# The first tap of a short convolution on ScalarE instead of GpSimd, in a hybrid attention and convolution block

## The edit

In both stages ScalarE writes tap 0, by an activation with Copy and a scale for each partition, in place of GpSimd's tensor_scalar. Beside the last head it does so in the step of the conv unit's cx product, ahead of that step's exp. In the mixing pass the two taps of quad q-1 stand behind all four PSUM copies of quad q, ahead of the copy of P1 of quad q+1. GpSimd keeps the two-column "head" and "carry" copies, the high product z, and y.

```diff
         for q in range(NQ):
             self.act_quad(E, q)
+            if q:
+                self.act_tap0_of(E, q - 1)
...
     def act_conv(self, E, t, n):
         c, m = divmod(n, 3)
+        if m == 1:
+            self.act_tap0(E, c)
         if m:
             return
...
+    def act_tap0(self, E, c):
+        E.wait_ge(self.sem('head'), c + 1)
+        self.wait_free(E, ('cx', 0, c))
+        if c >= 2:
+            self.wait_free(E, ('cb', 0, c - 2))
+        E.activation(out=self.ub[c % 2], in_=self.z[:, 0:512], func=AF.Copy,
+                     scale=self.convw[:, c * 3:c * 3 + 1]).then_inc(self.sem('tap0'), 1)
+
+    def act_tap0_of(self, E, q):
+        if q % 3 == 2:
+            return
+        v = self.vq(q)
+        for e in (1, 0):
+            c, n, z = 2 * (v % 4) + e, 2 * v + 1 - e, self.zz[e]
+            E.wait_ge(self.sem('zh' if e else 'zl'), v + 1)
+            E.wait_ge(self.sem('head'), n + 9)
+            if n >= 6:
+                E.wait_ge(self.sem('y'), 4 * ((n - 6) // 4 + 1))
+            if n == 4:
+                E.wait_ge(self.sem('oT'), 32)
+            E.activation(out=self.us[n % 6], in_=z[:, 0:512], func=AF.Copy,
+                         scale=self.convw[:, c * 3:c * 3 + 1]).then_inc(self.sem('tap0'), 1)
...
     def pool_z(self, E, q):
...
             E.wait_ge(sem('head'), n + 9)
-            if n >= 6:
-                E.wait_ge(sem('y'), 4 * ((n - 6) // 4 + 1))
-            if n == 4:
-                E.wait_ge(sem('oT'), 32)
-            E.tensor_scalar(out=self.us[n % 6], in0=z[:, 0:512], scalar1=self.convw[:, c * 3:c * 3 + 1], scalar2=0.0,
-                            op0=ALU.mult, op1=ALU.add).then_inc(sem('tap0'), 1)
             E.tensor_copy(out=self.carry[c], in_=z[:, 512:514]).then_inc(sem('carry'), 1)
...
     def pool_conv(self, E, c):
...
         self.wait_free(E, ('cx', 0, c))
-        if c >= 2:
-            self.wait_free(E, ('cb', 0, c - 2))
-        E.wait_ge(sem('head'), c + 1)
-        E.tensor_scalar(out=u, in0=z[:, 0:512], scalar1=self.convw[:, c * 3:c * 3 + 1], scalar2=0.0, op0=ALU.mult,
-                        op1=ALU.add).then_inc(sem('tap0'), 1)
         E.tensor_copy(out=cr, in_=z[:, 512:514]).then_inc(sem('carry'), 1)
```

More of the change, by code:

```diff
@@ L2010, in pool_conv @@
         sem = self.sem
-        z, u, cr = self.z, self.ub[c % 2], self.carry[c]
+        z, cr = self.z, self.carry[c]
         if c == 0:
```

## What the kernel has to compute

```python
h = rmsnorm(x, g_norm_mix) * (1.0 + scale1) + shift1
q, k, v, cb, cc, cx, g_a, g_b = jnp.split(h @ w_in, split_pts, axis=-1)
# mixer A: dilated window attention of 12 heads, merged -> y_attn
# mixer B: short gated convolution, CONV_K = 3, 1024 channels, 4096 positions
u = causal_short_conv(cc * cx, conv_w)        # depthwise: three taps, w (3, C)
y_conv = (cb * u) @ w_branch_conv
merged = sigmoid(g_a + ba) * y_attn + sigmoid(g_b + bb) * y_conv
x = x + gate1 * (merged @ w_out)
# then: a squared-ReLU MLP and a last norm
```

## The kernel as it stood

| what | value |
|---|---|
| time, median of 3 runs | 2284.35 us (2284.04 to 2284.85) |
| the profiled execution's own time | 2283.59 us |
| its span, slowest core (all 8: 2275.0 to 2282.0) | 2282.0 us |
| TensorE matmul busy | 2203.7 us (97%) |
| VectorE busy | 1489.3 us (65%) |
| ScalarE busy | 1054.1 us (46%) |
| GpSimd busy | 823.4 us (36%) |

### Its profile

The page is one execution under the profiler, slowest core; times in us unless marked ns, Lnnn a source line. Parts: engine busy times, 40 slices in busy tenths (PEclk is TensorE's granted clock), DMA queues, the critical chain, the costliest instruction groups (busy, mean ns, idle before and its releaser), DMA issues.

```text
span 2282.0 us, 42858 instructions; the slowest of 8 cores (2275.0 to 2282.0 us)
## 1 busy us (share of the span) xinstructions
PE 2203.7 (97%) x13324; PEld 1276.7 (56%) x13324; DVE 1489.3 (65%) x2098; ACT 1054.1 (46%) x1871; POOL 823.4 (36%) x905
## 2 busy tenths in 40 slices
PE   4989999999998999999999999999999999999998
PEld 3545555555554888886666666644444444444443
DVE  4654256776777788887666666687666675565564
ACT  2552254656563433344444455478877871111111
POOL 0011197747532577764111111200000123444443
PEclk9999999999999999999999999999999999999999
DMA  9978546568867568648555554656656556444442
GB/s 260 257 230 239 152 153 188 141 163 220 217 157 196 175 153 155 144 150 266 178 178 167 171 185 153 210 192 171 159 132 166 172 176 214 177 167 184 167 165 111
DMA packets 127588, 411.59 MB, mean 180 GB/s; under 512 B 11268, under 2 KB 61572, under 8 KB 107400
## 3 DMA queue, kind: packets, MB, share of 16 engines
q1 hardware_dynamic: 104472, 315.51, 42.5%
q0 software_dynamic: 21168, 90.19, 17.9%
q10 hardware_dynamic: 1728, 3.15, 0.4%
HBM read 311.29 MB, written 154.14 MB: 204 GB/s over the span
## 4 chain that ended last, share of the span: by engine, by line
PE 87%; DMA 6%; DVE 3%; issue 2%; ACT 1%; POOL 1%; SPq 0%; DVEq 0%; ACTq 0%; POOLq 0%
PE ps L515 19%; PE ps L614 16%; PE ps L640 16%; PE ps L380 13%; PE ps L253 6%; PE ps L532 5%; PE ps L573 4%; DMA big<-x 3%; PE ps L539 2%; PE ps L447 1%; DMA big<-wmix 1%; DMA big<-hTd 1%; PE ps L406 1%; PE ps L421 1%; PE ps L586 1%
## 5 line engine op out<-in xcount | busy, mean ns | idle before, releaser
L515 PE MATMUL ps<-big 128*128 128x256 bf16 x4144 | 463.4, 273 | 6.5 <-DVE big L1157 4.5
L515 PEld LDWEIGHTS ps<-big 128*128 128x128 bf16 x4144 | 403.0, 98 | 66.7 <-issue 13.7
L614 PE MATMUL ps<-big 128*128 128x512 bf16 x1792 | 388.4, 379 | 3.7 <-DVE big L1610 1.5
L640 PE MATMUL ps<-big 128*128 128x512 bf16 x1792 | 387.4, 379 | 2.7 <-ACT big L730 1.6
L380 PE MATMUL ps<-big 128*128 128x512 bf16 x1536 | 361.4, 380 | 0.0
L614 PEld LDWEIGHTS ps<-big 128*128 128x128 bf16 x1792 | 174.6, 98 | 216.4 <-issue 7.7
L640 PEld LDWEIGHTS ps<-big 128*128 128x128 bf16 x1792 | 175.1, 98 | 214.8 <-issue 4.1
L380 PEld LDWEIGHTS ps<-big 128*128 128x128 bf16 x1536 | 143.3, 98 | 145.0 <-issue 3.5
L2036 POOL TENSOR_TENSOR big<-big 128x512 bf16<-128x512 f32 x64 | 85.1, 1330 | 348.9 <-DVE big L1215 348.6
L1355 DVE TENSOR_TENSOR big<-ps,big 128x384 f32<-128x384 f32 (+1 forms) x192 | 121.2, 632 | 135.3 <-PE ps L408 135.1
L253 PE MATMUL ps<-big 128*128 128x512 bf16 x768 | 174.3, 384 | 11.7 <-DVE big L1315 6.7
(11 more groups left out here) (187 smaller groups left out, 3264.0 us busy)
## 6 DMA issues: line engine op xcount, KB each, us to landing
big<-x SPq DMA_DIRECT2D x64, 512.0 KB, 7.4
fd<-big SPq DMA_DIRECT2D x128, 256.0 KB, 3.0
big<-fd SPq DMA_DIRECT2D x32, 1024.0 KB, 8.1
big<-wsd SPq DMA_DIRECT2D x34, 896.0 KB, 8.0
big<-hsd SPq DMA_DIRECT2D x14, 1792.0 KB, 11.7
big<-w_ada SPq DMA_DIRECT2D x24, 1024.0 KB, 9.2
wsd<-big POOLq DMA_DIRECT2D x20, 1024.0 KB, 10.4
x1s<-big SPq DMA_DIRECT2D x32, 512.0 KB, 4.0
```

What stands on the lines that cost most here:

```text
L515: mm = E.matmul(self.psf(b)[:, s * 256:(s + 1) * 256], lhsT=self.ws[tiles[s]][:, wi, k, :], rhs=h[:, hi, k, :], start=first and s == 0 and ...
L614: mm = E.matmul(self.psf(b), lhsT=self.w1t[q][:, wi, k, c * 128:(c + 1) * 128], rhs=h[hi][:, k, :], start=first and k == 0, stop=k == 3, s ...
L640: mm = E.matmul(self.psf(b), lhsT=rows[:, j, :], rhs=self.w2t[q][:, c, wi, :], start=first and j == 0, stop=j == 15, skip_group_check=True)
```

## Expected

The prediction took TensorE to bound the mixing pass. About 1.1 us of stall in each of 14 groups gave +15 us, less 3 us for VectorE waits and the last head: +12 us, 2296 us, range 2286 to 2306.

## Measured

The edit cost 1.2% of the run time.

The changed kernel is slower: the ratio to before is 1.0124, with a 95% interval of 1.0083 to 1.0164; the median of its six executions is 2320.91 us against 2284.19. Slow executions, in which the cores of one die show a clearly lower granted clock (here 2499.0 and 2701.62 us, at 0.81 to 0.91), count in every median of this document and in no ratio.

A forecast was written before the change was run, and what follows sets the result against it.

The forecast's parts named there:

- this chain: Mixing pass, second z quad: taps wait for GpSimd's high z and delay the P1 copy, so TensorE stalls 0.8 us before P6.
- the stall per group of three quads: Mixing pass: TensorE loses about 1.1 us in each of 14 groups of three quads, +15 us.
- about no stall: Mixing pass, one quad before the second z quad: the taps also push the P1 copy, with about no stall there.
- what the delay does to z: VectorE's P2 add and taps, then GpSimd's next z, come up to 0.9 us later; less contention returns perhaps 0.5 us.
- The credit for what goes away: Mixing pass and last head: 3 us taken back for lighter VectorE waits and the last head, the head under 1 us.
- The way to the other side: Mixing pass: without 56 tensor_scalars z is early enough, VectorE's taps speed up, 4.2 us of waits go: about 2281 us.

## Afterwards

### Why the direction was right and the size was not

**The main cause.** ScalarE executes in order, and in the mixing pass the two new taps were put ahead of its copy of P1, the first block product of each quad. Only that copy frees the PSUM bank into which TensorE writes P6 next. The taps wait for a z (the product cc * cx) that GpSimd ends late, and TensorE, which bounds the pass, then waits for the copy: 26.8 us in 27 waits, where before it waited 4.4 us there, for VectorE (core 6). With the same taps moved just behind that copy the waits are gone and the kernel takes 2275.93 us, faster than before (ratio 0.9967, 0.9954 to 0.9980). The books for the whole change: +26.8 for the P1 copy, -4.4 for VectorE's waits that vanish, -3.5 beside the last head (2280.62 against 2284.14 us with that part alone) make +18.9; measured were +19.4 us in the two executions with the clock of before.

**The mechanism, as forecast.** The prediction named this chain, z on GpSimd, two taps, P1 copy, P6 on TensorE, and put its cost at +12 us, 2296 us in all, with 2306 as the upper bound. With the clock of before on all cores it came out at 2303 to 2304 us, inside the range with a loss 1.6 times the forecast one. That it stayed inside owes something to luck: the stall was put 11.8 us too low and the credit against it 4.9 us too low, and the two errors partly cancel. The median, 2320.91 us, lies outside. Executions with a lower granted clock raise it beyond that loss, which the prediction had no term for: in the profiled one core 3 had 0.81 from 60 to 180 us and lost its 24 us against core 6 ahead of both changed stages. Why the clock fell there is open.

**The step that failed: the stall per group of three quads.** It was put at 1.1 us, 15 us for 14 groups. It measured 1.32 + 0.59 = 1.91 us in most groups, and 26.8 us in sum. About 8.1 us of the missing 11.8 is a stop that was put at nothing, and 3.7 us is the size of the other stop. Of the two quads in three that make z, call the one that follows straight on the y products the first.

First, only the second z quad was given a stall; the first was said to have "about no stall". The timeline of the kernel before had the number for it:

```profile
892.09 1.27 POOL L1894 TENSOR_TENSOR big<-big 128x512 f32<-128x512 f32 x1
```

High z ends at 893.36 there; two taps of 0.60 and a copy of 0.60 give 895.16 at the earliest, while TensorE was due to start P6 at 894.64, which is 0.28 us (from a product's end to its copy) and 0.89 us (its eight matmuls) ahead of the P6 copy at 895.81. That is a stall of about 0.5 us, by the same sum that was made for the other quad. In most other groups z took 1.73 us there, and the sum gives about 0.4 us (on core 6: z until 773.43, P6's copy at 776.03). After the change the stop measured 0.58 to 0.75 us, 13 times. GpSimd is late in this quad because it comes there straight from the y products of the quad before (the last two ran until 891.41), not because of the taps.

Second, the larger stop took 1.34 us on average (14 times) where 1.1 was put: 0.8 for the chain and 0.3 for what the delay does to z. From the end of z to TensorE's restart it took 903.59 - 901.39 = 2.20 us; the prediction had 1.94, to the end of the copy. Part of that is the tap, priced at 0.60 us, the length of a copy out of PSUM. It took 722 ns (median of 56), and two in a row 1.33 to 1.38 us instead of 1.20. The kernel before had the better row for it, the sigmoids of the gates (L787), which like the taps read SBUF and one value for each partition; L962 reads SBUF without such a value:

```profile
L787 ACT ACTIVATE big<-big 128x512 f32<-128x512 f32 x128 | 84.1, 710 | 1.1 <-DVE big L1172 0.2
L962 ACT ACTIVATE big<-big 128x512 f32<-128x512 f32 x192 | 112.8, 622 | 68.9 <-DVE big L1610 68.9
```

By the table of the Trainium skill, page "VectorE: DVE Perf Modes", section "The TRN2 errata", a ScalarE instruction from SBUF to SBUF costs (224 + 512) cycles at 1.2 GHz against (172 + 512) from PSUM, 613 and 570 ns as an estimate. The trace agrees in the direction and nearly in size where no value for each partition is read, 622 against 597 ns. The taps' 722 ns is more; that the value for each partition makes the rest fits these rows and was not tried by itself.

**The credit for what goes away was too small.** The prediction took back 3 us for VectorE's waits and the last head together, and allowed under 1 us for the head. It was 4.4 + 3.5 = 7.9 us. Beside the last head VectorE's tap 1 had overlapped GpSimd's next multiplication, which stood right behind the tensor_scalar: on core 6 the multiplication ran for 1.50 us from 720.75 and tap 1 for 1.68 us from 721.12. With only that part changed the multiplication no longer stood behind a tensor_scalar, and the mean of tap 1 fell from 1281 to 874 ns:

```profile
L1402 DVE SCALAR_TENSOR_TENSOR big<-big 128x512 f32<-128x512 f32 x8 | 10.2, 1281 | 0.1
```

```profile
L1430 DVE SCALAR_TENSOR_TENSOR big<-big 128x512 f32<-128x512 f32 x8 | 7.0, 874 | 0.0
```

Eight times 0.41 us is 3.3 us, about what was gained. That this is what shortened TensorE's waits there was not tried by itself.

**The way to the other side.** It was that z comes early enough without the tensor_scalars. It does not: high z comes at the head of GpSimd's work in a quad, ahead of where the tensor_scalar stood, and waits for the last taps or for the y products. In the second z quad it started 0.06 to 0.22 us behind the start of ScalarE's P7 copy before, and 0.31 to 0.32 us behind it after, once 0.61: later, not earlier. Taking work away behind an instruction does not make that instruction earlier.

### What to carry to other kernels

When work moves to an engine with much idle time (ScalarE was 39% busy here), ask not how long it takes but what stands behind it in that engine's order, and when its input comes. Where TensorE is the bound, an instruction that may wait for another engine belongs behind the copy that frees TensorE's next PSUM bank, not ahead of it: here that one move was worth 28 us. When a stall is worked out for one step of a repeating pattern, do the same sum for every step of the pattern, and price a new instruction by one in the trace that reads the same kind of memory and operands.

### What the runs showed of the hardware

VectorE's instructions with two inputs in SBUF stretched in these traces while GpSimd computed, and its adds with one input in PSUM did not. In the kernel with the taps behind the P1 copy the low z (two SBUF inputs) took 1.48 us where GpSimd's high z overlapped it for 0.94 us, and 2.22 us where all 1.27 us of that z fell inside it; before the change it took 0.69 us at this second place, when GpSimd's z came only behind it. The P2 add, which reads PSUM, took 0.67 to 0.69 us everywhere, beside GpSimd's y products too. GpSimd can be the one that is stretched: before the change its high z took 1.27 us in the second z quad of three and mostly 1.71 to 1.73 us in the first, where the low z had started just ahead of it and took its 0.69 us. The Trainium skill, page "GPSIMD Engine Reference", section "Key points", says that GpSimd shares its SBUF interfaces with VectorE and names two SBUF inputs as a case of contention; the trace agrees.

Taking 56 tensor_scalars off GpSimd moved this contention rather than removing it. These are VectorE's three SBUF-only groups in the mixing pass, taps 1 and 2 and (x28) the low z, 754 to 1020 us (busy us, mean ns, idle before), first before the change and then with the taps behind the P1 copy:

```profile
L1202 DVE SCALAR_TENSOR_TENSOR big<-big 128x512 f32<-128x512 f32 x56 | 68.7, 1226 | 5.8
L1199 DVE SCALAR_TENSOR_TENSOR big<-big 128x512 f32<-128x512 f32 x56 | 50.5, 903 | 0.0
L1185 DVE TENSOR_TENSOR big<-big 128x512 f32<-128x512 f32 x28 | 30.8, 1100 | 2.9
```

```profile
L1232 DVE SCALAR_TENSOR_TENSOR big<-big 128x512 f32<-128x512 f32 x56 | 66.9, 1194 | 5.8
L1215 DVE TENSOR_TENSOR big<-big 128x512 f32<-128x512 f32 x28 | 42.9, 1533 | 2.9
L1229 DVE SCALAR_TENSOR_TENSOR big<-big 128x512 f32<-128x512 f32 x56 | 41.5, 740 | 0.0
```

The sums are 150.0 and 151.3 us. The taps got shorter (119.2 to 108.4 us) and the low z longer (30.8 to 42.9 us), and yet all waits of TensorE for VectorE went away. The waits before came in the quad of each three in which VectorE has four taps but no low z ahead of its P5 add, which would explain it; this was not tried by itself.
